# Down rows four to a partition, gate and up columns read with a step of four

### What is the reference?

```python
xb = h[buf_tok].reshape(nb, MOE_BLOCK, d)

def expert_block(args):
    xblk, e = args
    return (jax.nn.silu(xblk @ w_gate[e]) * (xblk @ w_up[e])) @ w_down[e]

yb = lax.map(expert_block, (xb, block_e)).reshape(buf, d)
y = jax.ops.segment_sum(yb.astype(jnp.float32) * buf_w[:, None], buf_tok, num_segments=t)
return x + y.reshape(bsz, s, d).astype(x.dtype)
```

### Which lines change?

The down matrix is loaded with row 4q + k at position k of partition q; before it was row 128k + q. For the features to meet these rows, group h of the gate and up products now takes the weight columns h, h + 4, h + 8, ... of the 512, where it took the 128 neighbouring columns from 128h on. All three sets of buffers are changed alike. Matmuls, their sizes and their order, the waits and the bytes loaded stay as they are.

```diff
         def gate_up_columns(p, k, h):
 
-            o, w = k * F + h * (F // NQ), F // NQ
+            o, w = k * F + h, F // NQ
             if p < 2:
-                return gate_up[p][:, :, o:o + w]
+                return gate_up[p][:, :, k * F:(k + 1) * F].rearrange("p a (c g) -> p a c g", g=NQ)[:, :, :, h]
             gap = (place[("rg", "sq")[k // 4]] - place["hT"]) // 4 - 4 * F * (k // 4)
-            return bass.AP(gate3.tensor, o, [[wide_n, P], [gap, 2], [1, w]])
+            return bass.AP(gate3.tensor, o, [[wide_n, P], [gap, 2], [NQ, w]])
...
                 elif which == 2:
-                    dst, src = slot4[(2, 5, 6)[p]], src.rearrange("a b (k q) n -> q (a b k) n", q=P)
+                    dst, src = slot4[(2, 5, 6)[p]], src.rearrange("a b (q k) n -> q (a b k) n", q=P)
```

### Where does the old version spend its time?

The page is one execution under the profiler, slowest core; times in us unless marked ns, Lnnn a source line. Parts: engine busy times, 40 slices in busy tenths (PEclk is TensorE's granted clock), DMA queues, the critical chain, the costliest instruction groups (busy, mean ns, idle before and its releaser), DMA issues. The chain is left out here.

```text
span 2236.4 us, 47745 instructions
## 1 busy us (share of the span) xinstructions
PE 1959.5 (88%) x18418; PEld 1361.7 (61%) x18419; DVE 883.3 (39%) x2047; ACT 651.2 (29%) x1249; POOL 230.7 (10%) x445
## 2 busy tenths in 40 slices
PE   6999999999897987896489999999997998977773
PEld 4777677778754554553267776777886555534441
DVE  4685565435421211121348754843454221211112
ACT  3346654233211111111234466431332111111110
POOL 2000000000011211121300000000000222211112
PEclk8999999999988998998789999999998999988996
DMA  9422122224699999999822221121455999999994
GB/s 286 184 88 76 38 76 76 75 76 153 271 373 422 422 424 422 422 423 421 299 72 76 76 76 61 70 97 39 149 202 225 373 421 424 421 423 423 421 425 164
DMA packets 129832, 540.12 MB, mean 242 GB/s; under 512 B 20608, under 2 KB 22848, under 8 KB 110640
## 3 DMA queue, kind: packets, MB, share of 16 engines
q1 hardware_dynamic: 110048, 497.06, 55.4%
q0 software_dynamic: 19456, 41.77, 5.4%
q10 hardware_dynamic: 240, 0.09, 0.0%
HBM read 512.92 MB, written 28.05 MB: 242 GB/s over the span
## 5 line engine op out<-in xcount | busy, mean ns | idle before, releaser
L844 PE MATMUL bank<-hT_r,ring_r 128*128 128x512 f32 x1632 | 536.1, 402 | 12.3 <-DVE ring_r L1253 7.3
L844 PEld LDWEIGHTS bank<-hT_r,ring_r 128*128 128x128 f32 x1632 | 311.2, 191 | 94.9 <-issue 28.8
L844 PE MATMUL bank<-X_r,ring_r 128*128 128x512 f32 x816 | 321.8, 394 | 0.0
L625 POOL DMA_DIRECT2D results_by_slot<-work x384 | 190.7, 497 | 898.0 <-ACT work L1151 843.7
L1484 DVE TENSOR_TENSOR PT<-PT,bank 128x128 f32<-128x128 f32 x96 | 27.6, 288 | 602.9 <-ACT PT L1147 602.9
L1253 DVE TENSOR_TENSOR ring_r<-ring,ring_r 128x1024 fp32r<-128x1024 f32 x166 | 201.6, 1222 | 135.7 <-ACT ring_r L1003 132.3
L889 PE MATMUL bank<-hn,PT 128*32 128x256 f32 x3136 | 192.0, 384 | 3.7 <-DVE PT L1448 3.7
L1003 ACT ACTIVATE ring_r<-ring 128x1024 fp32r<-128x1024 f32 x166 | 172.8, 1052 | 55.0 <-PE bank L844 35.3
L924 PE MATMUL bank<-mix,S 128*32 128x256 f32 x2176 | 140.0, 415 | 44.7 <-DMA mix<-in_w_up 44.7
L844 PEld LDWEIGHTS bank<-X_r,ring_r 128*128 128x128 f32 x816 | 155.7, 191 | 34.2 <-issue 3.6
L924 PE MATMUL bank<-ring,S 128*32 128x256 f32 x1984 | 129.4, 419 | 44.3 <-DMA ring<-in_w_up 39.8
(11 more groups left out here) (195 smaller groups left out, 2497.6 us busy)
## 6 DMA issues: line engine op xcount, KB each, us to landing
ring<-in_w_in SPq DMA_DIRECT2D x28, 2048.0 KB, 7.9
mix<-in_w_up SPq DMA_DIRECT2D x22, 2048.0 KB, 31.1
mix<-in_w_gate SPq DMA_DIRECT2D x22, 2048.0 KB, 28.1
ring<-in_w_up SPq DMA_DIRECT2D x22, 2048.0 KB, 29.5
ring<-in_w_gate SPq DMA_DIRECT2D x22, 2048.0 KB, 26.2
ring<-in_w_down SPq DMA_DIRECT2D x22, 2048.0 KB, 31.9
mix<-in_w_down SPq DMA_DIRECT2D x22, 2048.0 KB, 33.9
down<-in_w_down SPq DMA_DIRECT2D x20, 2048.0 KB, 32.1
```

Source lines behind the costliest of these rows:

```text
L625: pl.dma_start(ybuf[bass.ds(g * BLK, BLK), 256 * h:256 * (h + 1)], yrow[p][BLK * h:BLK * (h + 1), :]).then_inc(y_out[p], 16)
L844: ins = pe.matmul(ps[:, :], stationary, moving, start=first and j == 0, stop=last and j == 2)
```

### What were the times without the change?

| what | value |
|---|---|
| median of three runs | 2238.12 us (2236.96 to 2238.63) |
| profiled execution, its own time | 2238.03 us |
| profiled execution, its span | 2236.4 us |
| PE busy | 1959.5 us, 88% |
| DVE / ACT / POOL busy | 39% / 29% / 10% |
| DMA packets | 129832, of them 110640 under 8 KB |
| bytes moved by DMA | 540.12 MB |
| blocks of 32 rows, both layers | 96 |
| PE idle ahead of gate/up matmuls (L924) until an up load landed | 44.7 + 39.8 + 32.9 us |

### What was expected?

The prediction took the weight stream to bound the expert stages: 31 us could go from 58 down loads, 25 us kept, strided reads mostly hidden, giving 2213 us, range 2195 to 2430 us.

### Faster or slower?

Slower: a run takes 9.0% more time than it did.

The changed kernel takes 2437.89 us, median of four runs (2436.26 to 2439.33), against 2237.86 us before, also the median of four: 1.0896 times as long, interval 1.0883 to 1.0909.

A forecast was written before the change was run, and what follows sets the result against it.

The forecast's parts named there:

- the strided read as hidden: Gate and up matmuls: price of reading every fourth float32 left open; up to about 1.2 us per block would mostly hide.
- its likeliest case: Whole kernel: faster down loads, strided reads mostly under the weight stream, 2213 us; chance of faster 0.52.
- the cheap case: Gate and up matmuls: strided reads cost up to about 1.2 us per block, mostly hidden under the weight stream.
- the doubled case: Gate and up reads double from 3.65 to 7.3 us per block, ending near 2430 us; chance of slower 0.40.
- the other side: Expert stages: strided reads slow the kernel, block period 12.1 us, two layers end near 2430 us; slower 0.40.
- the prediction's other case: Expert stages: doubled reading time, 48 blocks need 580 us where the stage had 480; chance of slower 0.40.
- four reads at once: Gate and up matmuls: strided reads can't feed four groups at once, so 3.65 us double to 7.3 us.
- What the change was to bring: Down loads in the saturated stream: 0.54 us each for 58 loads, 31 us could go, 25 us kept.
- dips of the rate: Weight stream: 390 and 385 GB/s about every 16 us, 426 and 435 beside; taken for down loads by inference.
- Its own row of 120 us: Profile row of the expert stages cited for the weight stream setting the pace, at 415 to 422 GB/s.
- the hoped-for 430: Rate in GB/s for down loads in longer runs: 4.88 us a load against 5.42 us at 387 GB/s.
- the slack: TensorE gaps ending when an up load lands: 117 us over 96 blocks, hiding up to about 1.2 us per block.

### Why was the prediction wrong?

**The cause.** The kernel became 9% slower since the gate and up matmuls take one float32 from each 16-byte piece of a partition. A matmul record of 256 such columns took 632 ns in place of 379 ns, a block's gate and up product 7.47 us in place of 3.65 us. With only this part of the change the kernel took 2439.9 us, with both parts 2437.9 us, with neither 2237 us.

**The step that failed** was to take the strided read as hidden. The prediction said that the price was open, that up to 1.2 us a block would vanish in TensorE's gaps, and set its likeliest case, 2213 us, as if the price were below that. It was 3.8 us a block, of which 2.1 us (201 us over 96 blocks) reached the total. No row of the trace spoke for the cheap case. With the price open, the doubled case was as good a forecast, and 0.40 for slower was too little.

**The size of the other side** was nearly right: the prediction's other case had twice the reading time, a block period of 12.1 us (11.89 measured) and a total near 2430 us (2437.9 measured). Its own terms, two layers of 580 us in place of 480 us, add up to 2438 us; "near 2430" rounded them down, the range ended at that number, and the result lay 8 us outside. That 2438 us came out to the microsecond is luck in part: it took 48 blocks a layer where there were 47 and 49, and left out the end of the last block. Its reason was wrong: four reads at once were blamed. With one column group at a time, a single strided record still went in only every 0.45 us, and the kernel took 3994 us. The limit is one of each read, 1.77 ns for each 16-byte piece.

**The 16-byte piece.** Two variants read two columns of each piece, one as every second column, one as two neighbours of every four. Both have records of 388 ns, and their first layer, which has the same 47 blocks in every run, took 482.7 and 483.7 us from its first gate and up matmul to its first result added, against 481.5 us before and 574.2 us with the step of four. Their totals, 2237.1 and 2221.5 us, are no measure, as they have 95 and 91 blocks in place of 96. This shows that a step, or a jump of 16 bytes, is not dear in itself: what tells the dear read from the cheap ones is how many pieces 256 columns are spread over. That a piece has 16 bytes, and not 32 at twice the price, no run here shows. The Trainium skill, in "Advanced Engine Details and Errata", section "SBUF Cachelines", says that SBUF has lines of 16 bytes and that at least two hits on a line are needed to hide the access time. This case's traces agree: 379 ns with four hits, 388 ns with two, 632 ns with one.

**What the change was to bring** was real but smaller. The prediction had 0.54 us for each of 58 down loads and 25 us in all, from dips of the rate to 390 and 385 GB/s in windows of 4 us that it took for the down loads. With the routing held fixed, the down layout alone took 11.1 us off (2229.1 to 2218.0 us). The term was mis-sized because it was read from two low windows of 4 us, and such windows scatter by themselves: with the down rows in 16 KB runs they still lay between 408 and 449 GB/s. Its own row of 120 us had bounded it: the 6.29 MB of an expert take 14.91 us at the 422 GB/s measured there and 14.63 us at the hoped-for 430, 0.28 us an expert and 16 us for 58. Over a whole stage the rate went only from 422 to 428 GB/s. The first run of this part alone came out at 2213.4 us, the very number of the prediction, by luck: it had 92 blocks in place of 96, as other expert results in the first layer change the routing of the second.

**Why the gain is not in the result.** A faster stream helps only while the stream is the limit. With the strided reads TensorE needs 11.9 us a block, 559 and 583 us for the 47 and 49 blocks of the two layers, where the whole stages took 482 and 489 us before, and the stream falls to 312 GB/s. The down layout then gives 2 us or nothing (2437.9 against 2439.9 us).

**That the slack hides part of it** was right, and there was more slack than the prediction counted. At 3.82 us a block the price is 367 us for 96 blocks, and the spans differ by 201 us, so about 1.7 us a block was hidden and not 1.2 us. Of the 166 us, 117 us are waits for up loads that went away. Some 46 us more are matmuls that before ran at a lower clock after such waits: the gate and up matmuls were busy for 396.5 us, where 96 blocks of 3.65 us are 350 us.

### What carries over to other kernels?

In this kernel the float32 moving operand of TensorE could be strided almost for free as long as two columns came from each aligned 16 bytes; with one column from each, a block's product took twice as long. Other types and unaligned starts were not run. When a new layout in memory makes the matrix engine read with a step, price the read first: it is paid in every block, while longer DMA runs were worth 1.4% of the rate. And where a kernel's work hangs on its data, as with routing, an experiment that changes values must hold the routing fixed, or its total says little.

### What was not expected of the hardware?

- Strided reads of four column groups did not disturb each other here: four records per 0.453 us side by side, one per 0.45 us one after the other.
- In the kernel before, the records ran at half pace after an idle wait for a load: one block's 64 records took 6.55 us in place of 3.65, with a wait of 4.84 us before them. Over the 6.6 us of that block the granted clock was 0.55 of 2.4 GHz, close to the lower of its two levels, 1.2 GHz. The mean over the whole kernel was 0.944. In the changed kernel, without such waits, it was 0.977, and 1.00 in the expert stages, where TensorE was busy for 117.16 of 120 us. Two rows of before:

```profile
1983.44 6.55 PE L924 MATMUL bank<-ring,S 128*32 128x256 f32 x64 [4.84 <-DMA ring<-in_w_up]
```

```profile
1983.40:1990.00 6.60, 6.56 (x68) 3.54 (x72) 0.00 (x0) 0.00 (x0) 0.00 (x0) 0.55 1.06 436
```

- With all weight loads of the experts in runs of 16 KB (some of the up loads 8 KB) the stream moved at 427 to 429 GB/s in windows inside the stages; with a third of the bytes in 4 KB runs it moved at 421 to 423.
